# Hybrid SSD and sparse-attention step on eight cores: sample's rows counted on ScalarE, stores issued by SyncE, projection groups and the work behind the choice of keys placed anew

## The diff under test

- The rounds: sample's set is counted by ScalarE (sum of signs) behind its first set, no longer by VectorE.
- Stores of projected groups to HBM are issued by SyncE's queue, between the weight loads, instead of ScalarE's.
- All eight `zs` groups are made while the spilled blocks are projected (before: six, and two later), and the two `C` groups one block earlier.
- ScalarE's stream places the rounds at 2.6 us each (before 3.4), and reloads, mask stores and softplus's logarithm by a planned time behind the choice instead of fixed groups; the first reload stands ahead of the mask stores.
- The sums over later tokens (weights of the states) are made from pairs and fours of tiles, which VectorE adds up first, with 6 matmuls instead of 14.

```diff
--- before.py
+++ after.py
@@ -133,9 +133,9 @@
 
 
 SPILL = [("B", 0), ("B", 1), ("x", 7), ("x", 3)]
-OWN_EARLY = 6
+OWN_EARLY = 8
 C_AFTER = (1, 3)
-OWN_FIRST = 2
+OWN_FIRST = 0
 LEAD = 2
 
 
@@ -178,9 +178,9 @@
         for n, cut in enumerate(all_cuts):
             group(b, cut)
             done += k[0] == "raw"
-            if k == whole[-1] and n in C_AFTER:
+            if k == whole[-2] and n in C_AFTER:
                 group(block("C", C_AFTER.index(n)), C_CUT)
-            while early < OWN_EARLY * done // n_chunks:
+            while early < OWN_EARLY * (done + 1) // n_chunks:
                 group(block(*own.pop(0)), OWN_CUT)
                 early += 1
 
@@ -339,6 +339,7 @@
         sp_e, sp_d = b.a, b.sp_d
         soft = b.map("soft", relu_at - 2 * NTL * H * 4)
         sp_u, sp_l = (soft(n, [P, NTL, H]) for n in ("sp_u", "sp_l"))
+        of_pairs, of_fours = sp_u[:, 0:PT // 2, :], sp_u[:, PT // 2:PT // 2 + 4, :]
         xw = b.map("xw", b.xw_at)("xw", [P, NXW, 4, P])
         assert b.xw_at + NXW * 4 * P * 4 <= after_S
 
@@ -431,20 +432,20 @@
         stores = [i for i, g in enumerate(GROUPS) if g[1] in ("K", "V", "raw", "zs")]
         store_of = {i: n for n, i in enumerate(stores)}
         last_store = stores[-1]
-        n_stores, b_out = {}, [0] * NST
+        n_stores, b_out = {}, [[0] * NST for _ in SPILL]
         count_in = [0] * NST
         for n, i in enumerate(stores):
             n_stores[i] = count_in[n % NST]
             n_copies = 2 if GROUPS[i][1] in ("K", "V") and GROUPS[i][3] >= PRE else 1
             count_in[n % NST] += n_copies
             if GROUPS[i][1] == "raw":
-                b_out[n % NST] = count_in[n % NST]
+                b_out[GROUPS[i][2]] = list(count_in)
 
         def group_us(i):
             return (2 * GROUPS[i][4] if GROUPS[i][1] == "V" else GROUPS[i][4]) * 3 * KT * 0.00043
 
 
-        ROUND_US, FIRST_US, HALVES_US = 3.4, 16.0, 9.0
+        ROUND_US, FIRST_US, HALVES_US = 2.6, 14.0, 8.0
         sums_before, at, n = {}, 0.0, 0
         last_raw = max(i for i, g in enumerate(GROUPS[:NMADE]) if g[1] == "raw")
         for i in range(kdw_groups[-1] + 2, last_raw + 1):
@@ -457,7 +458,18 @@
 
         EXP_BEFORE = kdw_groups[-1] + 6
 
-        MASK_BEFORE = [last_raw, last_raw + 1, last_raw + 2]
+        CHOICE_US = FIRST_US + ROUNDS * ROUND_US + HALVES_US
+
+        def behind(us):
+
+            past = 0.0
+            for i in range(kdw_groups[-1] + 2, last_raw + 1):
+                past += group_us(i)
+                if CHOICE_US + us <= past:
+                    return i
+            return last_raw
+        MASK_BEFORE = [behind(us) for us in (16.0, 29.0, 36.0)]
+        LOGARITHM_BEFORE = min(behind(40.0), last_raw)
         LATE = GROUPS[last_raw + 1][0]
 
         def by_act(blk):
@@ -495,8 +507,8 @@
             for i in ORDER:
                 for piece in X_PIECES.get((i, 0), ()):
                     x_piece(*piece)
-                if i == EXP_BEFORE or i in convs[2:2 + 5]:
-                    first_conv(convs.index(i) - 1 if i in convs else 0)
+                if i in (EXP_BEFORE, convs[0], convs[2]):
+                    first_conv({EXP_BEFORE: 0, convs[0]: 1, convs[2]: 2}[i])
 
                 if waiting and i > qi_groups[-1]:
                     half(i)
@@ -520,6 +532,8 @@
                 if i - 1 in kdw_groups:
                     rows(kdw_groups.index(i - 1))
                 n = conv_of.get(i)
+                if n in (6, 7):
+                    first_conv(n - 2)
                 if n is not None:
 
                     for k in {0: (), 1: (), 2: (0, 1)}.get(n, (n - 1,)):
@@ -569,6 +583,31 @@
         with nc.Block() as block:
             @block.sync
             def _(sp):
+                def store(i):
+                    _, kind, k, c0, w = GROUPS[i]
+                    slot = store_of[i] % NST
+                    sp.wait_ge(evac, i + 1)
+                    src = st[:, slot, 0:w]
+                    if kind == "raw":
+                        sp.dma_start(b.raw_sp[k, :, c0:c0 + w], src).then_inc(st_out[slot], 16)
...
+                    else:
+                        sp.dma_start(b.zs_sp[k], src).then_inc(st_out[slot], 16)
+
                 def load_w(blk, halves=(0, 1)):
                     slot, old = SLOTS[blk]
                     if old is not None:
@@ -606,8 +645,12 @@
                 load_w(NSW + NSX + 1)
                 load_x(3)
                 load_x(4)
-                for blk in range(NSW + NSX + 2, NBLK):
-                    load_w(blk)
+                for i in range(NMADE):
+                    for blk in range(NSW + NSX + 2, NBLK):
+                        if LAST_USE[SLOTS[blk][1]] == i:
+                            load_w(blk)
+                    if i in store_of:
+                        store(i)
 
                 for s in sorted(range(NSW), key=lambda s: LAST_USE[LAST_IN[s]]):
                     sp.wait_ge(proj, LAST_USE[LAST_IN[s]] + 1)
@@ -705,12 +748,19 @@
                     if k != 4:
                         return
 
-                    pe.wait_ge(pre_v, 12)
+                    pe.wait_ge(pre_v, 14)
                     n = PT * H
-                    flat = b.a[:, 0:PT, :].rearrange("p t h -> p (t h)")
-                    mm(PS[:, 6, 0:n], b.after[:, :], flat, start=True, stop=False)
-                    for s in range(1, PT):
-                        last = mm(PS[:, 6, 0:n - s * H], b.ones[:, :], flat[:, s * H:], start=False, stop=(s == PT - 1))
+                    sums = PS[:, 6, 0:n].rearrange("p (t h) -> p t h", h=H)
+                    mm(sums, b.after[:, :], b.a[:, 0:PT, :], start=True, stop=False)
+                    mm(sums.rearrange("p (c e) h -> p c e h", e=2)[:, :, 0, :], b.ones[:, :],
+                       b.a[:, 0:PT, :].rearrange("p (c e) h -> p c e h", e=2)[:, :, 1, :], start=False, stop=False)
+                    four = PS[:, 6, 0:12 * H].rearrange("p (c e h) -> p c e h", e=4, h=H)
+                    mm(four[:, :, 0:2, :], b.ones[:, :],
+                       of_pairs[:, 1:7:2, :].unsqueeze(2).to_broadcast([P, 3, 2, H]), start=False, stop=False)
+                    for s in range(1, 4):
+                        last = mm(four[:, 0:4 - s, :, :], b.ones[:, :],
+                                  of_fours[:, s:4, :].unsqueeze(2).to_broadcast([P, 4 - s, 4, H]), start=False,
+                                  stop=(s == 3))
                     last.then_inc(suffix, 1)
 
                 def turn(i):
@@ -741,7 +791,7 @@
             @block.scalar
             def _(act):
                 cp, ac = nc.scalar.copy, nc.scalar.activation
-                pending, next_back = [], [1]
+                next_back = [1]
 
                 def cached():
                     act.wait_ge(kc_in, 16)
@@ -772,34 +822,6 @@
                         kk = slice(4 * kh, 4 * kh + 4)
                         cp(weight_of(blk, 0)[:, kk, :], weight_of(blk, 2)[:, kk, :]).then_inc(w_hi, 1)
 
-                def send():
-
-                    while pending:
-                        i = pending.pop()
-                        _, kind, k, c0, w = GROUPS[i]
-                        slot = store_of[i] % NST
-                        act.wait_ge(evac, i + 1)
-                        src = st[:, slot, 0:w]
-                        if kind == "raw":
-                            act.dma_start(b.raw_sp[k, :, c0:c0 + w], src).then_inc(st_out[slot], 16)
...
-                        else:
-                            act.dma_start(b.zs_sp[k], src).then_inc(st_out[slot], 16)
-
                 def store_mask(j):
                     act.wait_ge(chosen, CHOSEN - 5 * (NSEL - 1 - j))
                     act.dma_start(b.masks[0:SROWS[j], S_OFF[j]:S_OFF[j] + SEL[j][1]], mask_at(j)).then_inc(mask_st, 16)
@@ -809,12 +831,11 @@
                     i = back[m]
                     k, c0, w = SPILL.index(GROUPS[i][1:3]), GROUPS[i][3], GROUPS[i][4]
                     n = conv_of[i]
-                    if m == 0:
+                    if c0 == 0:
                         for s in range(NST):
-                            act.wait_ge(st_out[s], 16 * b_out[s])
+                            act.wait_ge(st_out[s], 16 * b_out[k][s])
                     if n == NRAW - 1:
                         assert last_store < min(pres)
-                        send()
                         for s in range(NST):
                             act.wait_ge(st_out[s], 16 * count_in[s])
                     wait(act, conv, 4 * (n - NRAW + 1))
@@ -846,15 +867,20 @@
                         reload(next_back[0])
                         next_back[0] += 1
                     if blk is None:
-                        ends_of(i)
+                        if back_of[i]:
+                            ends_of(i)
                         return
-                    if i == last_raw + 2:
-                        reload(0)
-                    if i in MASK_BEFORE:
-                        store_mask(MASK_BEFORE.index(i))
```

(100 more changed lines are left out.)

## The computation

```python
def project(x, w_in):
    h = jnp.einsum('bld,de->ble', x, w_in)          # x: 2048 prompt tokens (and 8 x 16 of sample) x 1024
    z_s, xbc, dtr, q, k, v, z_a, qi, ki, wi = jnp.split(h, cuts, axis=-1)

def causal_dwconv(xbc, conv_prev, conv_w, conv_b):   # then silu
    out = conv_b + xpad[:, 0:L] * conv_w[0]
    for j in range(1, CONV_W):                       # CONV_W = 4
        out = out + xpad[:, j:j + L] * conv_w[j]

# ssd_branch
    dt = jax.nn.softplus(dt_raw + dt_bias)
    a_neg = -jnp.exp(a_log)
    # chunked scan: states weighed by exp(sum of a = dt * a_neg over later tokens)

# dsa_attend
    s = jnp.einsum('bqhd,bld->bqhl', qi, ki_all) * IDX_DIM ** -0.5
    score = jnp.einsum('bqh,bqhl->bql', wi * IDX_HEADS ** -0.5, jax.nn.relu(s))
    score = jnp.where(admissible[None], score, -jnp.inf)
    top_val, top_idx = lax.top_k(score, k_sel)       # the choice of keys
    # softmax attention with ALiBi over the chosen keys, gated by SiLU(z_a)

# merge_and_norm: concatenate both branches, @ w_out, residual, layer norm
```

## Where the time went without the edit

| | us |
|---|---|
| time, median of 3 runs | 849.96 |
| lowest to highest | 846.81 to 866.01 |
| the profiled execution's own time | 847.54 |
| its span, slowest core (core 5) | 845.7 |
| spans of the eight cores | 834.8 to 845.7 |

### Its profile

The page is one execution under the profiler, slowest core; times in us unless marked ns, Lnnn a source line. Parts: engine busy times, 40 slices in busy tenths (PEclk is TensorE's granted clock), DMA queues, the critical chain, the costliest instruction groups (busy, mean ns, idle before and its releaser), DMA issues. The chain is left out here.

```text
span 845.7 us, 12059 instructions; the slowest of 8 cores (834.8 to 845.7 us)
## 1 busy us (share of the span) xinstructions
PE 755.5 (89%) x4652; PEld 658.8 (78%) x4652; DVE 620.8 (73%) x1038; ACT 358.9 (42%) x639; POOL 213.7 (25%) x145
## 2 busy tenths in 40 slices
PE   5789989999997997699899999699997999999893
PEld 4666677998886886578788988697886788778792
DVE  3689987999999999779987764345555776774454
ACT  3235453465365522433332222453336746465232
POOL 5310022102233356201101000286647700004002
PEclk9999999999999999799999999999899999999997
DMA  8910011213222337111101100284355000022621
GB/s 256 285 47 26 13 64 69 70 51 112 90 71 82 101 107 202 49 32 51 63 27 51 39 19 8 80 263 183 100 161 188 1 12 1 13 100 88 214 100 53
DMA packets 37705, 74.86 MB, mean 89 GB/s; under 512 B 5136, under 2 KB 16304, under 8 KB 35856
## 3 DMA queue, kind: packets, MB, share of 16 engines
q1 hardware_dynamic: 24032, 54.06, 20.3%
q10 hardware_dynamic: 13616, 20.04, 7.2%
HBM read 59.54 MB, written 14.54 MB: 88 GB/s over the span
## 5 line engine op out<-in xcount | busy, mean ns | idle before, releaser
L668 PE MATMUL PS<-x_xh,w_wh 128*128 128x512 f32 (+3 forms) x416 | 156.2, 375 | 14.2 <-ACT staged_st L882 5.4
L668 PE MATMUL PS<-x_xl,w_wh 128*128 128x512 f32 (+3 forms) x416 | 153.1, 368 | 0.0
L668 PE MATMUL PS<-x_xh,w_wl 128*128 128x512 f32 (+3 forms) x416 | 152.8, 367 | 0.0
L994 POOL TENSOR_TENSOR w_wl<-w_raw_w_raw,w_wh 128x512 fp32r<-128x512 f32 (+1 forms) x54 | 79.0, 1471 | 134.1 <-ACT w_wh L773 131.8
L668 PEld LDWEIGHTS PS<-x_xh,w_wh 128*128 128x128 f32 (+1 forms) x416 | 78.7, 189 | 28.7 <-issue 7.1
L1117 DVE TENSOR_SCALAR_CACHE_REDUCE spare_spare<-index_S,all_few 128x2048 bf16<-128x2048 f32 (+1 forms) x66 | 99.3, 1542 | 0.0
L668 PEld LDWEIGHTS PS<-x_xl,w_wh 128*128 128x128 f32 (+1 forms) x416 | 78.6, 189 | 13.9
L668 PEld LDWEIGHTS PS<-x_xh,w_wl 128*128 128x128 f32 (+1 forms) x416 | 78.9, 190 | 12.7
L930 ACT ACTIVATE PS<-index_S,all_few 128x1920 f32<-128x1920 f32 (+1 forms) x33 | 61.6, 1867 | 62.6 <-DVE all_few L1126 46.0
L1057 DVE SCALAR_TENSOR_TENSOR state_acc<-raw_raw,all_par,state_acc 128x512 f32<-128x512 f32 (+2 forms) x117 | 78.4, 670 | 4.2
L992 POOL CAST w_wh<-w_raw_w_raw 128x512 fp32r<-128x512 f32 x28 | 24.2, 864 | 212.2 <-DMA w_raw_w_raw<-in_w_cols 212.2
(11 more groups left out here) (361 smaller groups left out, 1908.5 us busy)
## 6 DMA issues: line engine op xcount, KB each, us to landing
w_raw_w_raw<-in_w_cols SPq DMA_DIRECT2D x50, 256.0 KB, 3.9
w_raw_w_raw<-in_w_cols SPq DMA_DIRECT2D x16, 512.0 KB, 4.0
out_raw_raw<-in_w_out SPq DMA_DIRECT2D x8, 1024.0 KB, 7.2
x_raw_x_raw<-in_x_T SPq DMA_DIRECT2D x2, 2048.0 KB, 13.4
raw_sp<-staged_st ACTq DMA_DIRECT2D x12, 256.0 KB, 2.4
raw_raw<-raw_sp ACTq DMA_DIRECT2D x8, 257.5 KB, 2.7
v_sp<-staged_st ACTq DMA_DIRECT2D x8, 256.0 KB, 2.0
k_raw_k_raw<-k_sp SPq DMA_DIRECT2D x2, 1024.0 KB, 9.1
```

The source lines that it names most:

```text
L668: last = mm(PS[0:cols, i % 4, 0:w], weight_of(blk, a)[:, kt, 0:cols], x_of_tokens(x, kt, c0, w), start=(kt == 0 and n == 0), stop=(kt == K ...
L994: gp.tensor_tensor(weight_of(blk, 1)[:, kk, :], raw_part, high_part, ALU.subtract).then_inc(w_lo, 1)
```

## Expected

From 154 to about 450 us TensorE bounds at first, then VectorE and TensorE share it. Gains of 19 us less some 7 us of waits net about 12: 849 to 837 us, 823 to 852 in 8 of 10 cases.

## On the chip

Run time went up by 1.7%.

The changed kernel is slower: 860.56 and 865.06 us, beside 846.81 and 849.96 us of the kernel before, a ratio of 1.017 with a 95% interval of 1.0124 to 1.0215. (The medians over all executions, 886.78 and 857.99 us, hold executions in which one die ran at a lower granted clock; the ratio leaves those out.) The profiled execution took 865.06 us, its span is 863.0 us on core 0, and the cores span 849.5 to 863.0 us.

What follows compares the result with a forecast made beforehand.

Steps and rivals of the forecast that it cites:

- The step that took VectorE's freed time for time won: Between 250 and 450 us: freeing VectorE earlier wins back TensorE's idle spans, 25.6 us of 200, part of 11.8 in 300 to 350.
- the term of 7 us for rounds planned too short: ScalarE's stream: rounds planned at 2.6 us run about 3.6, PSUM full; waits of 5.4 us grow by some 7.
- Rounds 0.45 us shorter, 15 us in all: Rounds of 139 us, about 4.1 each: 0.45 us less a round, 15 in all, so masks and convolutions start earlier.
- ScalarE's copies would delay rounds: Rounds: ScalarE becomes the longer arm, with a second pass of about 0.7 us, and its PSUM copies delay rounds.
- Softplus's wait and the sum matmuls, 9 us together: TensorE: its wait of 7.1 us on softplus goes, and fewer sum matmuls save about 2 us more.
- the clock give back 2 us: Less idling gives back about 2 us of the clock, which was 0.93 there.
- The named way to the slow side, weight loads behind stores: SyncE: weight loads behind stores come late; twenty extra us, 12 not won, give 868 us; slower by over 2%: 0.08.

## Review

### Why the prediction was wrong

The prediction gave 837 us, 12 us faster; the kernel became 1.7% slower, about 14 us. Two steps failed. The step that took VectorE's freed time for time won had the path wrong, and the term of 7 us for rounds planned too short was worth 18 to 22 us. **The main cause is one line of constants.** The change plans the rounds of the choice in ScalarE's stream at 2.6 us each, and they last 3.13 us. With only these constants set back to 3.4, 16 and 9 us, all else of the change kept, the kernel took 0.991 of the kernel before (0.9875 to 0.994), and the last projected group that goes to HBM was copied out of PSUM 176 us after the first round instead of 195. The same line put into the kernel before made that 3.4% slower. That the whole gap follows this line is shown by these two runs; the line holds three constants, and which of them counts for how much was not separated.

How it works shows in ScalarE's timeline, core 5 of the changed kernel (start us, duration us):

```profile
195.96 0.56 ACT L906 COPY staged_st<-PS 128x512 f32<-128x512 f32 x1
196.47 1.87 ACT L955 ACTIVATE PS<-index_S,all_few 128x1920 f32<-128x1920 int16 x1
...
198.37 0.72 ACT L955 ACTIVATE spare_spare<-index_S,all_few 16x528 bf16<-16x528 int16 x1
...
199.61 1.87 ACT L955 ACTIVATE PS<-index_S,all_few 128x1920 f32<-128x1920 int16 x1 [0.43 <-DVE all_few L1152]
...
202.22 0.56 ACT L906 COPY staged_st<-PS 128x512 f32<-128x512 f32 x1
202.74 1.87 ACT L955 ACTIVATE PS<-index_S,all_few 128x1920 f32<-128x1920 int16 x1
```

One round starts every 3.13 us, and two stand between two copies out of PSUM, so a copy comes every 6.26 us. TensorE makes a value group in 5.4 us (in the kernel before, two were copied every 10.8 us). With four banks TensorE can run ahead for a while, then it goes at ScalarE's pace. Over the first six of the nine value groups, the plan at 2.6 us puts 13 rounds, or 41 us of ScalarE, where TensorE needs 32; at 3.4 us it puts 9 rounds, 28 us. On core 0 all four banks were full at 207.3 us, and TensorE waited 3.98 us for a copy. Then comes the recoding between the two halves of the choice, for which the first round of the second half waits in ScalarE's stream, and every copy behind it waits too:

```profile
221.06 1.87 ACT L955 ACTIVATE PS<-index_S,all_few 128x1920 f32<-128x1920 f32 x1 [7.07 <-DVE all_few L1199]
```

That is core 0 as well. TensorE itself had three freed banks by then and was busy throughout from 215 to 235 us; its next waits for copies, 3.13 and 2.86 us, ended at 238.7 and 249.3 us. The last value group was copied 11 us later than in the kernel before (64.4 for 53.5 us after the first round), the last stored group 17.6 us later.

Those 17.6 us can be added up from TensorE's own time between the first round and the copy of the last stored group (us, medians of the eight cores; the last column is an estimate, the busy time of twenty equal windows times what their granted clock lacks of 1):

| kernel | stretch | TensorE idle | waits for copies | waits for weights | lost to the clock |
|---|---|---|---|---|---|
| before | 177.5 | 7.5 | 2.9 | 4.5 | 0.8 |
| changed | 195.1 | 20.5 | 12.1 | 8.4 | 5.8 |
| changed, pace set back | 176.4 | 4.7 | 0.0 | 4.7 | 2.8 |
| changed, stores back on ScalarE | 194.3 | 16.7 | 12.9 | 3.4 | 7.4 |

About 9 us more of waits for copies, 4 of waits for weights and 5 of a lower clock make up the 17.6, and setting the pace back takes away all waits for copies and most of the rest. The Trainium skill, Perfetto Trace Analysis, section Matmuls, has independent groups rotate through PSUM banks so that the emptying of one overlaps the next group's matmuls; the kernel does that, and the trace shows where it ends: four banks covered the lag at first, and then TensorE stood, with a copy every 6.26 us beside a group of 5.4. The Trainium skill, PSUM — Partial Sum Buffer, section Engine vs sequencer instructions, calls ScalarE's queue a strict first in, first out; the trace agrees, since the copy of the last value group, which was ready by 207.3 us, stands behind the wait of 7.07 us and starts at 223.7.

The steps of the prediction, in turn:

- *Rounds 0.45 us shorter, 15 us in all.* The size was right: the last round starts 15.2 us earlier (117.4 for 132.6 us after the first), and the last mask is done 13.6 us earlier. ScalarE's second pass was estimated at 0.7 us and takes 0.72. The Trainium skill, ScalarE: Activation LUTs, section Rules for kernel authors, has about 0.3 us and 0.83 ns for each element, by which 528 elements would be an estimate of 0.74 us; the trace agrees. Between two rounds of the first half with nothing else between them, 3.60 us became 3.13; the 4.1 us of the prediction is the average with the recoding in it. That ScalarE's copies would delay rounds was wrong: rounds with a copy between them start 3.13 us apart like those without, as the copy takes up the 0.43 us in which ScalarE otherwise waits for VectorE.
- *Freed early, VectorE refills the idle spans of TensorE.* This step failed. VectorE was free earlier and then waited 23.5 us (core 0) for the reload of the fourth convolution, which comes only when the last stored group is in HBM. What sets that moment is TensorE and ScalarE, which were 17.6 us later. In the kernel before the two fell nearly together: the masks were done at 171.5 us and the last stored group at 177.5.
- *Softplus's wait and the sum matmuls, 9 us together.* The wait of 7.1 us of TensorE is gone, but in its place TensorE waits about 5 us for convolved inputs. From the last stored group to the end of the projections the medians are 188.4 us, before 192.4, so 4.0 us come back there, about half of what was counted. Behind the projections the changed kernel takes 315.0 us, before 311.1; why is open, and two runs with the pace set back have 315.3 and 311.9.
- *Rounds planned too short cost 7 us more.* The mechanism was named and its size was wrong: this is the term that turned the sign. It was scaled from TensorE's waits for copies before (5.4 us on core 5). Those waits did grow by 9 us, about what was said, but they are only one part of the price. The groups that came late also moved the reload for which VectorE waits, weights came later, and the clock fell, where the prediction had the clock give back 2 us. With the pace alone set back the kernel took 22 us less by the ratios and 18 us less by the times themselves (the two were not run side by side). The lag itself could have been estimated ahead from ScalarE's time between two copies against TensorE's time for a group: 41 against 32 us over the first six value groups.
- *The named way to the slow side, weight loads behind stores.* With the stores put back into ScalarE's stream, the kernel still took 1.010 of before (1.0064 to 1.0144), and its last stored group came only 0.8 us earlier. It is not the main cause. Its waits for weights were 5 us shorter (3.4 for 8.4), but with the stores left where they are and only the pace set back they were 4.7 us, about as before the change. That this way was priced at 868 us (849 and 20 us are 869), not far from the measured time, is luck.

The early mask stores were a suspect, too, since ScalarE stood 7.8 to 8.8 us before the first of them. With them 18 us later the last stored group did not move (195.6 us after the first round), and the kernel took 1.012 of before.

What stays of the change with the right pace is about 1% of gain, and it rests on the shorter rounds: with sample's rows counted by VectorE again, at the pace of 3.4 us, the kernel took 1.000 of before (0.9967 to 1.0034). Not tried were other paces, nor the regrouping by itself. The kernel before has the same fault in small: it plans 3.4 us, and its rounds last 3.6. Whether a longer plan there would have won the 1% without any other change is open.

### What to carry to other kernels

Where an engine that empties PSUM also does other work in order, compare its whole time between two copies with TensorE's time for one group; the waits that the profile shows are only the part that the banks no longer cover. With nothing but the shorter plan in the kernel before, they went from 5.4 to 23.3 us on core 5. When a repeated step gets shorter, measure its new period before its place in another engine's stream is planned with it: here 2.6 us was planned and 3.13 us was true, and the plan that came of it turned a gain of 1% into a loss of 1.7%. Before an engine is freed early, look for what its next step waits for; it may be the end of a stretch that other engines set.

### What the runs showed of the hardware

The clock fell in the stretch in which TensorE waited for ScalarE. Between 200 and 250 us core 0 was granted 0.92 of 2.4 GHz on the mean with 10 us of idle time in the changed kernel, and 0.88 with 14 us in the kernel before at the changed pace, while the kernel with the pace set back had 1.00 on core 0 and no idle time. These windows, core 0 of the kernel before at the changed pace and then of the kernel with the pace set back:

```profile
200.00:250.00 50.00, 35.74 (x200) 31.28 (x199) 48.84 (x96) 24.39 (x29) 11.10 (x12) 0.88 0.21 69
```

```profile
200.00:250.00 50.00, 50.00 (x298) 44.30 (x298) 47.87 (x78) 35.44 (x58) 26.65 (x20) 1.00 0.33 102
```

From the first round to the last stored group, the changed kernel lost 13 us more to idle time than the kernel before, and by estimate 5 us more to the clock (medians of the eight cores): a wait for a copy cost more than its own length.

The two levels of the clock show in how far apart matmuls of one shape start. Right behind the wait of 3.98 us, which ended at 211.3 us on core 0 of the changed kernel, they started 0.43 us apart, and from 215 us on 0.23 us apart. The granted clock was 0.66 from 210 to 215 us and 1.00 from 215 to 220, so the first pace is about that of the level of 1.2 GHz and the second that of 2.4:

```profile
211.86 0.63 PE L711 MATMUL PS<-x_xh,w_wl 128*128 128x512 f32 x1
212.29 0.63 PE L711 MATMUL PS<-x_xl,w_wh 128*128 128x512 f32 x1
...
215.23 0.40 PE L711 MATMUL PS<-x_xh,w_wl 128*128 128x512 f32 x1
215.47 0.40 PE L711 MATMUL PS<-x_xl,w_wh 128*128 128x512 f32 x1
```

A table load of ScalarE took 1.28 us each time that its functions changed; two of them stand in the stretch between the last mask and the fourth convolution of the changed kernel, where ScalarE had time left: core 0's was busy for 9.5 of 50 us from 300 to 350.
